# Issuing the second half of the next item's gather ahead of the second half of the down products

**Trace summary.** One profiled execution on the slowest core, in us unless ns is written; L12 is line 12 of the kernel. 1 busy time (PEld: TensorE's weight loads), 2 busy tenths in 40 slices (PEclk: granted clock), 3 DMA queues, 4 the chain that ended last, 5 costly groups with the idle time before them and its releaser, 6 DMA issues.

```text
span 1292.7 us, 17645 instructions
## 1 busy us (share of the span) xinstructions
PE 1094.8 (85%) x6296; PEld 557.6 (43%) x6297; DVE 349.0 (27%) x841; ACT 186.1 (14%) x376; POOL 4.6 (0%) x13
## 2 busy tenths in 40 slices
PE   7999978899977769678899997899999877766685
PEld 5676543344432334233577653444444333332232
DVE  0764650111111111112366453112012111111113
ACT  3233310000010000001323330011001000001000
POOL 0000000000000000000000000000000000000000
PEclk9999998899998889889899998899999988888888
DMA  9914399899999999999931534177999999999995
GB/s 374 390 66 177 130 425 426 365 417 426 427 426 430 427 428 427 428 400 421 419 158 66 194 130 199 74 317 315 426 404 429 428 428 427 428 428 427 428 402 221
DMA packets 37032, 444.65 MB, mean 344 GB/s; under 512 B 4352, under 2 KB 4608, under 8 KB 6144
## 3 DMA queue, kind: packets, MB, share of 16 engines
q1 hardware_dynamic: 35840, 439.91, 81.4%
q0 software_dynamic: 1152, 4.19, 0.8%
HBM read 443.04 MB, written 1.05 MB: 344 GB/s over the span
## 4 chain that ended last, share of the span: by engine, by line
PE 58%; DMA 36%; issue 4%; DVE 2%; ACT 0%; DVEq 0%; SPq 0%
DMA ring<-in_w_down_dram 36%; PE lo L613 13%; PE lo L625 10%; PE acc L524 9%; PE acc L502 5%; PE lo L600 5%; PE lo L732 3%; PE acc L588 3%; PE acc L690 2%; PE lo L588 1%; PE acc L566 1%; PE lo L554 1%; PE acc L486 1%; PE lo L790 1%; PE lo L543 1%
## 5 line engine op out<-in xcount | busy, mean ns | idle before, releaser
L625 PE MATMUL lo<-ring,work 128*32 128x512 f32 x2096 | 265.1, 652 | 135.0 <-DMA ring<-in_w_down_dram 118.4
L613 PE MATMUL lo<-ring,work 128*64 128x512 f32 x800 | 184.2, 617 | 27.8 <-issue 22.8
L625 PEld LDWEIGHTS lo<-ring,work 128*32 128x32 f32 x2096 | 71.2, 116 | 306.5 <-issue 169.8
L600 PEld LDWEIGHTS lo<-work,h 128*128 128x128 f32 x1152 | 144.2, 201 | 71.3 <-issue 65.0
L600 PE MATMUL lo<-work,h 128*128 128x128 f32 x1152 | 162.6, 292 | 3.6 <-DVE work L1357 1.9
L613 PEld LDWEIGHTS lo<-ring,work 128*64 128x64 f32 x800 | 59.4, 142 | 147.5 <-issue 142.9
L524 PE MATMUL acc<-ring 128*128 128x256 f32 x512 | 120.9, 392 | 0.0
L524 PEld LDWEIGHTS acc<-ring 128*128 128x128 f32 x512 | 99.6, 197 | 20.5 <-issue 7.4
L1072 ACT ACTIVATE work<-lo 64x512 f32<-64x512 f32 x24 | 14.2, 593 | 487.6 <-PE lo L625 487.6
L1436 DVE COPY work<-lo 128x512 f32<-128x512 f32 x24 | 16.6, 692 | 219.2 <-PE lo L625 219.2
L690 PE MATMUL acc<-work 64*128 64x512 f32 x264 | 65.6, 615 | 0.0
(11 more groups left out here) (195 smaller groups left out, 712.0 us busy)
## 6 DMA issues: line engine op xcount, KB each, us to landing
ring<-in_w_gate_dram SPq DMA_DIRECT2D x64, 2048.0 KB, 17.8
ring<-in_w_up_dram SPq DMA_DIRECT2D x64, 2048.0 KB, 24.6
ring<-in_w_down_dram SPq DMA_DIRECT2D x48, 2048.0 KB, 23.5
ring<-in_w_in_dram SPq DMA_DIRECT2D x24, 1024.0 KB, 26.1
work<-in_w_down_dram SPq DMA_DIRECT2D x16, 1024.0 KB, 25.5
ln_gb<-in_w_down_dram SPq DMA_DIRECT2D x16, 1024.0 KB, 27.5
ring<-in_w_out_dram SPq DMA_DIRECT2D x8, 1024.0 KB, 28.8
ln_gb<-in_ln_dram POOLq DMA_DIRECT2D x8, 512.0 KB, 11.4
```

What stands on the lines that cost most here:

```text
L600: mm = nc.tensor.matmul(lo[:, 2 + k // 4, (k % 4) * P:(k % 4 + 1) * P], h[:, t, k * P:(k + 1) * P], place_t[:, t], start=(k % 4 == 0 and t ...
L613: mm = nc.tensor.matmul(lo[half * W:(half + 1) * W, bank, :], lhsT, slot[:, at:at + 512], start=start, stop=stop, skip_group_check=True)
L625: return nc.tensor.matmul(lo[at * T:(at + 1) * T, bank, :], lhsT, slot[:, col:col + 512], start=start, stop=stop, skip_group_check=True)
```

**Old kernel.**

| what | value |
|---|---|
| time, median of 3 runs | 1293.93 us (1291.53 to 1295.33) |
| the profiled execution: its span | 1292.7 us |
| PE busy | 1094.8 us (85%) |
| DVE busy / ACT busy | 349.0 us (27%) / 186.1 us (14%) |
| moved by DMA | 444.65 MB, mean 344 GB/s |
| chain that ended last | PE 58%, DMA 36%, issue 4%, DVE 2% |
| mean granted TensorE clock | 0.922 |

**Task.**

```python
def grouped_moe(h, w_router, b_router, w_gate, w_up, w_down):
    ...
    # each token picks 2 of 16 experts; its rows are sorted by expert
    def expert_block(args):
        xblk, e = args
        a = jax.nn.silu(xblk @ w_gate[e]) * (xblk @ w_up[e])
        return a @ w_down[e]
    yb = lax.map(expert_block, (xb, blk_e)).reshape(rows, D).astype(jnp.float32)
    out = jnp.zeros((T + 1, D), jnp.float32).at[row_tok].add(yb * row_gate[:, None])[:T]
```

**Patch.**

`down_by_halves` takes `g` and issues the wait for `placeT_ready` and the eight products of `gather(range(4, KB))` between its two halves, ahead of its wait for the second half of the down matrix. The three kinds of item no longer issue them behind it.

```diff
-            def down_by_halves(products, odd, full, even_full, odd_full):
+            def down_by_halves(g, products, odd, full, even_full, odd_full):
...
                 with pe.Else():
                     pe.wait_ge(ring_full[DOWN], odd_full)
                     products((ring[:, DOWN, :], ring[:, DOWN + 1, :]), 0).then_inc(down_half, 1)
+                pe.wait_ge(placeT_ready, g + 1)
+                gather(range(4, KB))
                 pe.wait_ge(ring_full[DOWN + 2], full)
                 products((ring[:, DOWN + 2, :], ring[:, DOWN + 3, :]), 2).then_inc(down_done, 1)
...
-                down_by_halves(products, *downs)
-                pe.wait_ge(placeT_ready, g + 1)
-                gather(range(4, KB))
+                down_by_halves(g, products, *downs)
                 scatter_halves(g)
```

**Forecast.** The weight stream was taken to bound most of both expert stages, PE their starts; 4.0 us lost in PE-bound items less 2.4 us gained at layer ends gave +1.6 on 1293.9: 1295.5 us, between 1290 and 1301.

**After the run.** Slower: a run takes 1.5% more time than it did.

The changed kernel takes 1312.06 us (median of 5 runs, 1311.40 to 1314.56) against 1293.93 us: 18.1 us more, ratio 1.0152 (95% interval 1.0135 to 1.0169). Its profiled execution spans 1310.4 us.

What follows compares the result with a forecast made beforehand.

Steps and rivals of the forecast that it cites:

- What bounds the kernel: Through most of both expert stages the weight stream bounds; at the start of a stage PE (TensorE) does.
- The gather only changes place and the bare copy costs 0.8 us an item: Items where PE is the bound: the moved gather costs nothing itself, waiting for the copy of y adds 0.8 us.
- the bare wait for y: Between down products and scatter, PE waits for VectorE's copy of y: 0.69 us, with semaphores about 0.8 us.
- Five such items: PE-bound items in the chain of waits: about three in second layer, two in first; 5 x 0.8 = 4.0 us lost.
- The layer ends: Last item of each layer, no load following: gains 1.98 - 0.8, about 1.2 us; 2.4 us in two layers.
- Items that wait for the stream gain nothing: Where PE awaits the second half of down and the stream is full, the gather fills the wait: no gain.
- The rival: Follow-up theory, no chance given: later release of down's second half runs the weight stream dry; alone about 1310 us.

**Why the prediction was wrong.**

The main cause: at the start of each expert stage TensorE sets the pace, and there the change lengthens an item by 2.16 us (a narrow one from 28.30 to 30.46 us, from one first gate product to the next), because a gather that was free is now paid for. Over the first eight items this puts the work 14.7 us further behind in the first layer and 14.8 us in the second. By the traces these two sums and 0.7 us before them are lost; 9.5 us are made good between the first layer's eighth item and the second layer's first, 2.0 us later in the second layer, where the weight stream is full, and 1.0 us at its end. So 17.7 us are left, the difference of the profiled spans (1292.7 and 1310.4 us). The medians differ by 18.1 us.

- **What bounds the kernel**: the prediction had TensorE as the bound at the start of the stages and the weight stream later. That held: from 180 to 400 us the DMA share fell from 0.99 to 0.96, from 800 to 1010 us from 0.76 to 0.67, and from 1000 to 1100 us it is 1.01 in both kernels.
- **"The gather only changes place and the bare copy costs 0.8 us an item"**: this step failed. It took the span behind the down products as gather plus scatter, 3.9 us of products, from which the gather could be taken. Its wait for the copy was right (0.77 us measured), but the span is set otherwise: TensorE waits for the copy of y, issues the scatter, waits for the plan, goes back to the loop's head and reads the next item's expert and kind, and only then issues the next product. That takes 4.22 us from the last down product, with the gather in it, without it, and also with the gather both ahead and behind (1313.95 us, no more than 2 us above the change alone). So the cost of an item is not 0.8 us but 2.16 us: the gather, 1.98 us, and 0.17 us by which the parted halves of the down products take longer (3.65 + 3.61 against 7.09 us).
- That the span hangs on the reads at the loop's head and the wait for the plan was shown by moving them to where TensorE waits for the activation: the gap of 1.46 us behind the scatter vanished. With them moved, the two orders take 1280.54 us (gather behind) and 1286.15 us (gather ahead), 5.6 us apart instead of 18.1, and 1.02 us an item instead of 2.16. There the predicted term, the bare wait for y, is nearly what is left. Which of the two reads and the plan's wait takes how much was not separated.
- The Trainium skill, "Advanced Engine Details and Errata", section Sequencer Loop, says that a sequencer pushes an engine's instructions into a queue, and that a control instruction is started in the sequencer's own microcode. The trace agrees: the gap of 1.46 us had no products in it and went when control work was moved.
- **Five such items**: the second miss. The forecast counted two in the first layer and three in the second; seven in each got longer. In the first layer of the kernel before TensorE was the bound up to 363 us, though from 260 us on the DMA share was 0.99 to 1.01, and half of the delay gathered there stayed (15.4 us in the eighth item, 8.2 in the ninth).
- **The layer ends**: forecast 1.2 us gained by each. At the end of the second layer this held: from the start of the last down products to the end of the first scatter 4.99 us became 3.89, so 1.1. At the end of the first layer it failed: the last item no longer waited for the second half of down, and over its end the delay grew from 7.3 to 7.8 us. Both are small against the rest.
- **Items that wait for the stream gain nothing**: held; their spacing stayed near 28 to 30 us.
- The rival, that the second half of down is released 2 us later: alone it costs 5.8 us (1300.09 us against 1294.30 us for the kernel before in the same series), but none of that at the start of the stages. And eight useless products behind each scatter, which hold no release back within the item, bring 1310.14 us with a like course of delays (in the second layer 5.6, 19.4 and 18.8 us in the first item, the eighth and near the end, against 5.9, 20.7 and 18.7). There an item got 2.85 us longer, and shorter gaps behind the first items made up for the difference, so the close totals are in part chance. Lengthening of this size is enough to explain the loss; that the later release adds nothing at all in the changed kernel was not shown.

**What to carry to other kernels.**

Work that stands between an engine's last product and the next turn of a loop may be free even where the engine is busy nearly all the time. Measure the span from that last product to the next turn's first one: here it was 4.22 us with the gather in it and without it, so moving the gather out of it saved nothing, and the gather was paid for where it went. The place counts: eight products between the down products and the wait for y were free, and eight products behind the scatter lengthened an item by 2.85 us. Look first for what makes the span. Moving the reads of the next item's table ahead, with the gather left where it was, took the kernel from 1293.93 to 1280.54 us, but most of these 13 us did not come from the turns themselves, which got only 0.5 us shorter (28.30 to 27.81 us an item): in the second layer 6.2 us were won between the first item and the second, and 2.2 us over the six items behind.

**What was not expected of the hardware.**

A turn of TensorE's loop, from the end of the copy of y to the next item's first product, takes 3.3 to 3.6 us in both kernels where TensorE is the bound (the long gaps behind the first items of a layer aside), against 1.92 us of scatter in it, though the engine is busy for 27.97 of 29 us there (847 to 876 us, before). The reads and the plan's wait account for 1.46 us of it at least. No row shows one of TensorE's reads alone. Three reads of the same kind by VectorE show in its queue's rows as two pieces each, of 0.30 to 0.33 and 0.18 to 0.20 us (175.55 to 177.63 us, before), 0.52 to 0.55 us in all; two of them make an estimate of 1.1 us.

The long gaps behind the first two items (6.62 us at 191.24 and 6.14 us at 228.75 before) changed with the code around them: to 7.76 and 7.66 us in the changed kernel, to 5.63 and 0.27 us when the reads were moved in it, and to 4.63 and 1.11 us when they were moved in the kernel before. What they consist of was not tried.
